# Stacking the two cross products of a forgetting head's scores into one 128-row matmul

## The chip, the cores and the metric

The kernel runs on all 8 cores of one Trainium2 chip as one program. Each core owns 256 of the 2,048 queries and computes every key and value it needs by itself; nothing is exchanged between cores. The metric is device time in microseconds (us) of the slowest core, lower is better.

## The reference, cut to what matters

One layer of a hybrid encoder: a wide input projection feeds a latent-attention branch (8 heads of 96 dimensions), a forgetting-attention branch (8 heads of 64 dimensions) and a state-space branch (32 groups), which are gated, projected and merged. The change touches only the scores of the forgetting branch:

```python
q = rmsnorm(fq.reshape(Bsz, S, FOX_HEADS, FOX_HEAD_DIM), q_norm)
k = rmsnorm(fk.reshape(Bsz, S, FOX_HEADS, FOX_HEAD_DIM), k_norm)
log_f = jax.nn.log_sigmoid(ff + b_f)
cum = jnp.cumsum(log_f, axis=1)
# in swept_attention, for a block of 128 queries
logits = jnp.einsum('bqhd,bkhd->bhqk', q, k) * scale + (c_q - c_k)
p = jax.nn.softmax(jnp.where(allowed, logits, -jnp.inf), axis=-1)
out = jnp.einsum('bhqk,bkhd->bqhd', p, v)
```

## The kernel before, in words

Four stages follow each other on each core: the core's own side (`own_side`, projections of its own 256 tokens), the key side (`ke_` buffers, keys and values of all 2,048 tokens, stored to scratch memory), `attend` (both attentions and the state-space branch) and `merge`. A barrier lies between stages.

Every product of two fp32 operands is made of three single-pass matmuls. Each operand x is split into a lead (x rounded to the fast fp32r format) and a rest (x less lead), and the product is lead·rest + rest·lead + lead·lead, summed in PSUM. The rest·rest term is dropped.

In `attend` the 16 heads run one after the other: 8 forgetting heads (`x` = 1, 64 rows of keys and queries, `dims[1]` = 64) and then 8 latent heads (`x` = 0, 96 rows). Keys lie transposed in `k_lead`/`k_rest` (rows by 2,048 keys), queries in `q_lead`/`q_rest` (rows by 256 queries), each in three buffers (`KB` = 3) that heads take in turn. The lead buffers have extra rows (`full`): 5 more for a forgetting head (a row of the negated row maximum, and rows of cumulative gates against rows of ones), so 69, and 2 more for a latent head, so 98.

- `load_keys(i)` on SP's queue: the DMAs of one head's keys, queries and gate rows, `loads[i]` of them, all counted on one semaphore `k_in[b]`. For head i+2 it is issued when all scores of head i-1 are done, in front of `load_values(i+1)`. TensorE waits for the whole set once, before the first `window` of the head. GpSimd also waits for head 0's set before it starts on the state-space inputs.
- `window(i, n)`, lines 1480 and 1483: the row maxima. Six matmuls of 512 keys per head with the lead parts only, a mask matmul (bf16, identity by mask) on four of them in a forgetting head; VectorE reduces each (line 1740). They are done one head ahead.
- `row(i)`, line 1490: the negated maxima of head i are turned into a row, which VectorE copies into `q_lead` (line 1752). There is one such copy per head, and this document uses it as a clock of the heads: for head i+1 it comes between the fifth and the last block of head i.
- `score(n)`, lines 1510 to 1512: a head's scores are made in 6 blocks with 16 key tiles of 128 keys: four tiles each with 256, 192, 128 and 64 query columns (the later keys are seen by fewer queries). Each tile takes the three matmuls; the last key tile of every four adds a mask matmul (line 1514).
- ScalarE takes two exponentials of a block (lines 1644 and 1645), VectorE makes the rest of the probabilities (line 1760).
- `weigh(n - 2)`, lines 1529 to 1531: values by probabilities, three matmuls of 128 rows and 66 weight columns per tile.
- `state_space(n)`: pieces of the state-space branch, handed out over the blocks with a period of 11 blocks, on all engines.

The order on TensorE is written out by hand: for each block score, windows of the next head, state-space pieces, row, weigh.

Of the kernel before, what the change touches and what calls it, by code (L numbers as in the profile page):

```python
# [22 lines left out]
P = 128  # L23
# [17 lines left out]
H = 8  # L41
Q_RANK, KV_RANK, ROPE, NOPE, HD = 256, 128, 32, 64, 64
# [1154 lines left out]
def attend(nc, a, keep):  # L1197
# [22 lines left out]
    dims = (MQ, HD)  # L1220
    full = (MQ + 2, HD + 5)
    heads = [(1, h) for h in range(H)] + [(0, h) for h in range(H)]
    loads = [8 if x else 6 for x, h in heads]
    arrived = [16 * sum(loads[i % KB:i + 1:KB]) for i in range(NH)]

    s_uses = [("window", 0, n) for n in range(len(WINDOWS))] + [("row", 0, 0)]
# [12 lines left out]
    def at_phase(n, ph):  # L1239

        i, rest = divmod(n - START - ph, PERIOD)
        return i if rest == 0 and 0 <= i < NB else None

    with ExitStack() as ctx:
        m = Mem(nc, ctx, "at")
        k_lead, k_rest = ([m.sb(f"k_{n}{b}", [P, S], F32R) for b in range(KB)] for n in ("lead", "rest"))
        q_lead, q_rest = ([m.sb(f"q_{n}{b}", [P, OWN], F32R) for b in range(KB)] for n in ("lead", "rest"))
# [59 lines left out]
        with nc.Block() as block:  # L1307
            @block.sync
            def _(sp):
                def load_values(i):  # L1310
                    if i >= 2:
                        sp.wait_ge(weighted, PB * (i - 1))
                    x, h = heads[i]
                    names = (("mv_lead", "mv_rest"), ("fv_lead", "fv_rest"))[x]
                    for dst, name in zip((v_lead[i % 2], v_rest[i % 2]), names):
                        sp.dma_start(dst[:, :, :].bitcast(F32), a[name][h]).then_inc(v_in[i % 2], 16)

                def load_keys(i):
                    x, h = heads[i]
                    b = i % KB  # L1320
                    if i >= KB:
                        sp.wait_ge(scored, PB * (i - KB + 1))
                    todo = []
                    if x:
                        todo += [(k_lead[b][0:HD, :], a["fk_lead"][h]), (q_lead[b][0:HD + 3, :], a["q_lead"][0:HD + 3, H + h, :])]
                        for n in range(2):

                            r = slice(HD + 1 + n, HD + 2 + n)
                            todo.append((k_lead[b][r, :].rearrange("o (t s) -> o t s", s=P), a["cum"][2 + n][:, h:h + 1, :].rearrange("t h s -> h t s")))
                            r = slice(HD + 3 + n, HD + 4 + n)  # L1330
                            own_sums = a["cum"][n][:, h:h + 1, :].rearrange("(j e) h s -> h j e s", e=4)[:, :, 3, CHUNK:]
                            todo.append((q_lead[b][r, :].rearrange("o (j s) -> o j s", s=CHUNK), own_sums))
                        todo += [(k_rest[b][0:HD, :], a["fk_rest"][h]), (q_rest[b][0:HD, :], a["q_rest"][0:HD, H + h, :])]
                    else:
                        todo += [(k_lead[b][0:NOPE, :], a["mn_lead"][h]), (k_lead[b][NOPE:MQ, :], a["mp_lead"][h]),
                                 (q_lead[b][0:full[0], :], a["q_lead"][0:full[0], h, :])]
                        todo += [(k_rest[b][0:NOPE, :], a["mn_rest"][h]), (k_rest[b][NOPE:MQ, :], a["mp_rest"][h]),
                                 (q_rest[b][0:MQ, :], a["q_rest"][0:MQ, h, :])]
                    assert len(todo) == loads[i]
                    for n, (dst, src) in enumerate(todo):  # L1340
                        if i < KB and n == 2:
                            sp.wait_ge(ones_set, i + 1)
                        sp.dma_start(dst.bitcast(F32), src).then_inc(k_in[b], 16)

                def store_blocks(i):

                    sp.wait_ge(k_ready, i + 1)
                    sp.wait_ge(shifted, 16 * i)
                    sp.dma_start(a["toep"].rearrange("s c n -> c s n"), k_windows).then_inc(k_stored, 16)

                def load_blocks(i):
                    sp.wait_ge(k_stored, 16 * (i + 1))
                    sp.wait_ge(ss_done, i)
                    sp.dma_start(toep[:, :, :, :].rearrange("p s g o -> p (s g o)"), a["toep"].rearrange("s c n -> (s c) n")).then_inc(shifted, 16)


                load_keys(0)
                sp.dma_start(key_rows[MQ:P, :], a["key_rows"]).then_inc(rows_in, 16)
                load_values(0)
                load_keys(1)  # L1360
                sp.dma_start(par[:, :], a["par"]).then_inc(par_in, 16)
                load_keys(2)
                load_values(1)

                sp.dma_start(keep["w_glu"][:, :, :], a["s5_w_glu"]).then_inc(keep["glu_in"], 16)
                sp.dma_start(keep["b_glu"][:, :], a["s5_b_glu"]).then_inc(keep["glu_in"], 16)
                for n in range(PB, NB_):
                    i, b = divmod(n, PB)
                    if b == 0 and i + 2 < NH:
                        load_keys(i + 2)  # L1370
                    if b == LAG and i + 1 < NH:
                        load_values(i + 1)
                    for ph, work in ((6, store_blocks), (7, load_blocks)):
                        if at_phase(n, ph) is not None:
                            work(at_phase(n, ph))
# [81 lines left out]
            def _(pe):  # L1457
# [36 lines left out]
                def score(n):  # L1494
                    i, b = divmod(n, PB)
                    x, h = heads[i]
                    kts, j0 = BLOCKS[b]
                    width = OWN - j0 * CHUNK
                    kl, kr, ql, qr = (t[i % KB] for t in (k_lead, k_rest, q_lead, q_rest))
                    qs = slice(j0 * CHUNK, OWN)  # L1500
                    if b == 0:
                        pe.wait_ge(row_ready, i + 1)
                    if n >= ST:
                        pe.wait_ge(lead_ready, n - ST + 1)
                    for e, kt in enumerate(kts):
                        ks = slice(kt * P, (kt + 1) * P)
                        out = st_ps[n % ST][:, e * width:(e + 1) * width]
                        r, f = dims[x], full[x]
                        diagonal = x == 1 and kt % 4 == 3
                        nc.tensor.matmul(out, kl[0:r, ks], qr[0:r, qs], start=True, stop=False)  # L1510
                        nc.tensor.matmul(out, kr[0:r, ks], ql[0:r, qs], start=False, stop=False)  # L1511
                        ins = nc.tensor.matmul(out, kl[0:f, ks], ql[0:f, qs], start=False, stop=not diagonal)  # L1512
                        if diagonal:
                            ins = nc.tensor.matmul(out[:, 0:CHUNK], ident_b[:, :], maskT[:, :], start=False, stop=True)  # L1514
                    ins.then_inc(scored, 1)
# [103 lines left out]
                for n in range(NB_ + LAG):  # L1619
                    i, b = divmod(n, PB)  # L1620
                    if n < NB_:
                        score(n)
                    if i + 1 < NH:
                        for w in WIN_AT.get(b, ()):
                            window(i + 1, w)
                    state_space(n)
                    if b == PB - 2 and i + 1 < NH:
                        row(i + 1)
                    if n >= LAG:
                        weigh(n - LAG)  # L1630
                    if b == LAG + 1 and 1 <= i < NH:
                        turn_y(i - 1)
# [562 lines left out]
```

## Time and profile before

| | |
|---|---|
| median of 2 runs | 1262.49 us (1252.69 to 1272.29) |
| the profiled execution | 1263.69 us, span of its slowest core (core 6) 1262.0 us |
| TensorE matmul busy | 1061.8 us, 84% of the span |
| TensorE weight load busy | 869.6 us, 69% |
| VectorE busy | 649.3 us, 51% |
| ScalarE busy | 456.7 us, 36% |
| GpSimd busy | 285.6 us, 23% |

The profile shows one execution. PE is the TensorE matmul row, PEld its weight loads, which can run under a matmul; DVE is VectorE, ACT ScalarE, POOL GpSimd, SPq the queue of SyncE that issues DMAs. The ends of matmuls are modelled and overlap, so for TensorE the distance between two starts is what counts, not the duration. The granted clock is TensorE's, as a share of 2.4 GHz: 0.50 is the lower of its two levels (1.2 GHz).

### The profile page before, as it was taken

The numbers are of one execution on the slowest core, as the hardware profiler recorded it, in microseconds if no ns is written. First come the engines' busy times: TensorE is split into PE (matmuls) and PEld (weight loads), VectorE is DVE, ScalarE is ACT, GpSimd is POOL, SyncE is SP. The second block draws the span as 40 slices with busy tenths as digits, with TensorE's granted clock in tenths as the row PEclk, the third lists the DMA queues.
The fourth block names the chain that finished last, engine by engine and source line by source line (L and its number), as shares of the span: only waits on it lengthen the run. The fifth ranks groups of instructions, "written<-read, shape, count | busy, mean of one in ns | idle before, by whom it ended". The sixth has DMA issues, their size and how long they took to land. (4 is left out here: it accounts for less than half of the span.)

```text
span 1262.0 us, 14152 instructions; the slowest of 8 cores (1228.3 to 1262.0 us)
## 1 busy us (share of the span) xinstructions
PE 1061.8 (84%) x5018; PEld 869.6 (69%) x5018; DVE 649.3 (51%) x1383; ACT 456.7 (36%) x803; POOL 285.6 (23%) x276
## 2 busy tenths in 40 slices
PE   3979856996797779888992279999999999999798
PEld 2857645784576568776882157777777887888687
DVE  2688627433333333333453233756454787796383
ACT  4466446322222222223241214242424345535350
POOL 2104712000000000001000233353333347350000
PEclk9989886997898888777885556566555767778788
DMA  7847666599999999999999843433445466441760
GB/s 202 252 140 223 209 216 192 118 92 105 132 174 85 97 160 141 111 95 160 118 85 107 189 147 90 93 95 81 97 100 116 104 150 170 125 108 52 259 258 34
DMA packets 150438, 172.98 MB, mean 137 GB/s; under 512 B 74248, under 2 KB 120720, under 8 KB 145440
## 3 DMA queue, kind: packets, MB, share of 16 engines
q1 hardware_dynamic: 146224, 157.22, 68.7%
q0 software_dynamic: 4144, 14.86, 3.9%
q8 instruction: 40, 0.66, 0.2%
q14 instruction: 30, 0.25, 0.1%
HBM read 116.67 MB, written 55.38 MB: 136 GB/s over the span
## 5 line engine op out<-in xcount | busy, mean ns | idle before, releaser
L1644 ACT ACTIVATE at_probs<-at_st 128x512 f32<-128x512 f32 (+1 forms) x96 | 50.6, 527 | 245.1 <-PE at_st L1514 124.6
L1740 DVE TENSOR_REDUCE at_chunk_max<-at_s 128x1 f32<-128x512 f32 x96 | 65.0, 690 | 130.0 <-PE at_s L1480 67.2
L824 POOL TENSOR_TENSOR ke_x_rest<-key_xT,ke_x_lead 128x1024 fp32r<-128x1024 f32 x16 | 38.3, 2392 | 403.7 <-ACT ke_x_lead L925 403.7
L1030 DVE TENSOR_SCALAR ke_stat<-ke_stat 128x1 f32<-128x1 f32 x16 | 2.4, 152 | 233.0 <-ACT ke_junk L930 233.0
L113 PE MATMUL ow_blk<-ow_w_rest,ow_x_lead 128*128 128x512 f32 (+1 forms) x176 | 73.2, 416 | 35.6 <-DVE ow_w_rest L508 35.6
L1510 PE MATMUL at_st<-at_q_rest,at_k_lead 64*128 64x128 f32 (+7 forms) x256 | 98.2, 383 | 1.0 <-DVEq L1754 1.0
L1512 PE MATMUL at_st<-at_q_lead,at_k_lead 69*128 69x128 f32 (+7 forms) x256 | 97.7, 381 | 0.0
L1511 PE MATMUL at_st<-at_q_lead,at_k_rest 64*128 64x128 f32 (+7 forms) x256 | 87.1, 340 | 0.0
L1480 PE MATMUL at_s<-at_k_lead,at_q_lead 69*128 69x512 f32 (+1 forms) x96 | 50.3, 575 | 40.7 <-DMA at_q_rest<-scratch_q_rest 36.0
L1529 PE MATMUL at_o<-at_p_lead,at_v_rest 128*66 128x256 f32 (+3 forms) x256 | 84.1, 337 | 0.4 <-issue 0.2
L1760 DVE TENSOR_TENSOR at_p_rest<-at_probs,at_p_lead 128x512 fp32r<-128x512 f32 (+1 forms) x96 | 76.9, 802 | 7.5 <-ACT at_p_lead L1645 6.1
L508 DVE SCALAR_TENSOR_TENSOR ow_w_rest<-ow_w_raw,gain,ow_w_lead 128x512 fp32r<-128x512 f32 (+1 forms) x88 | 59.9, 742 | 35.7 <-ACT ow_w_lead L424 35.5
L1510 PEld LDWEIGHTS at_st<-at_q_rest,at_k_lead 64*128 64x128 f32 (+1 forms) x256 | 62.2, 243 | 18.3 <-issue 9.4
L1512 PEld LDWEIGHTS at_st<-at_q_lead,at_k_lead 69*128 69x128 f32 (+1 forms) x256 | 62.6, 244 | 15.8 <-issue 8.2
L1530 PE MATMUL at_o<-at_p_rest,at_v_lead 128*66 128x256 f32 (+3 forms) x256 | 73.2, 294 | 0.0
L1531 PE MATMUL at_o<-at_p_lead,at_v_lead 128*66 128x256 f32 (+3 forms) x256 | 73.0, 293 | 0.0
L114 PE MATMUL ow_blk<-ow_w_lead,ow_x_lead 128*128 128x512 f32 (+1 forms) x176 | 71.4, 406 | 0.0
L115 PE MATMUL ow_blk<-ow_w_lead,ow_x_rest 128*128 128x512 f32 (+1 forms) x176 | 71.2, 405 | 0.0
L424 ACT ACTIVATE ow_w_lead<-ow_w_raw,gain 128x512 fp32r<-128x512 f32 (+1 forms) x88 | 55.6, 694 | 42.8 <-DMA ow_w_raw<-in_w_own 32.4
L925 ACT ACTIVATE ke_x_lead<-key_xT 128x1024 fp32r<-128x1024 f32 x16 | 16.9, 1058 | 144.0 <-DMA key_xT<-in_xT 137.1
L113 PEld LDWEIGHTS ow_blk<-ow_w_rest,ow_x_lead 128*128 128x128 f32 x176 | 36.0, 204 | 45.2 <-DVE ow_w_rest L508 23.6
L1511 PEld LDWEIGHTS at_st<-at_q_lead,at_k_rest 64*128 64x128 f32 (+1 forms) x256 | 66.9, 261 | 0.0
(402 smaller groups left out, 2906.6 us busy)
## 6 DMA issues: line engine op xcount, KB each, us to landing
ow_w_raw<-in_w_own SPq DMA_DIRECT2D x40, 512.0 KB, 6.4
me_w_raw<-in_w_mix SPq DMA_DIRECT2D x10, 1024.0 KB
key_xT<-in_xT SPq DMA_DIRECT2D x16, 512.0 KB, 7.7
ke_x_tok<-in_x SPq DMA_DIRECT2D x16, 512.0 KB
key_w<-in_w_key SPq DMA_DIRECT2D x24, 256.0 KB, 5.0
scratch_fv_lead<-ke_fv_lead SPq DMA_DIRECT2D x16, 264.0 KB, 13.4
scratch_fv_rest<-ke_fv_rest SPq DMA_DIRECT2D x16, 264.0 KB, 15.0
scratch_mv_lead<-ke_mv_lead SPq DMA_DIRECT2D x16, 264.0 KB, 9.7
```

The source lines that it names most:

```text
L113: nc.tensor.matmul(out, v[0](k), w[1](k), start=first and k == 0, stop=False)
L114: nc.tensor.matmul(out, v[0](k), w[0](k), start=False, stop=False)
L115: ins = nc.tensor.matmul(out, v[1](k), w[0](k), start=False, stop=last and k == blocks - 1)
L508: ins = v.scalar_tensor_tensor(out=w_rest[:, n % RING, k, 0:width], in0=w_raw[:, n % RING, k, 0:width], scalar=gain[:, row:row + 1], in1=w ...
L1510: nc.tensor.matmul(out, kl[0:r, ks], qr[0:r, qs], start=True, stop=False)
L1511: nc.tensor.matmul(out, kr[0:r, ks], ql[0:r, qs], start=False, stop=False)
L1512: ins = nc.tensor.matmul(out, kl[0:f, ks], ql[0:f, qs], start=False, stop=not diagonal)
L1529: nc.tensor.matmul(out, v_rest[i % 2][:, kt, :], p_lead[:, n % RING, ps], start=kt == 0, stop=False)
L1530: nc.tensor.matmul(out, v_lead[i % 2][:, kt, :], p_rest[:, n % RING, ps], start=False, stop=False)
L1531: ins = nc.tensor.matmul(out, v_lead[i % 2][:, kt, :], p_lead[:, n % RING, ps], start=False, stop=kt == NT - 1)
L1740: v.tensor_reduce(chunk_max[r, i % 2, t, w:w + 1], s_ps[use % 2][r, :], AX.X, ALU.max).then_inc(s_out, 1)
L1760: tt(p_rest[:, n % RING, 0:cols], probs[:, n % RING, 0:cols], p_lead[:, n % RING, 0:cols].bitcast(F32), ALU.subtract).then_inc(rest_ready, 1)
```

## The change

The buffers `k_rest` and `q_rest` have 128 partitions, of which a forgetting head used 64. Now the keys' lead is loaded into rows 0 to 63 of `k_rest` and the keys' rest into rows 64 to 127; opposite to them `q_rest` gets the queries' rest in rows 0 to 63 and the queries' lead in rows 64 to 127. One matmul over all 128 rows then gives lead·rest + rest·lead. The third matmul (69 rows) and the latent heads are as before. A forgetting head loads 10 pieces instead of 8; `k_lead` and `q_lead` are still loaded.

```diff
-    loads = [8 if x else 6 for x, h in heads]
+    loads = [10 if x else 6 for x, h in heads]
...
-                        todo += [(k_rest[b][0:HD, :], a["fk_rest"][h]), (q_rest[b][0:HD, :], a["q_rest"][0:HD, H + h, :])]
+                        todo += [(k_rest[b][0:HD, :], a["fk_lead"][h]), (q_rest[b][0:HD, :], a["q_rest"][0:HD, H + h, :]),
+                                 (k_rest[b][HD:P, :], a["fk_rest"][h]), (q_rest[b][HD:P, :], a["q_lead"][0:HD, H + h, :])]
...
-                        nc.tensor.matmul(out, kl[0:r, ks], qr[0:r, qs], start=True, stop=False)
-                        nc.tensor.matmul(out, kr[0:r, ks], ql[0:r, qs], start=False, stop=False)
+                        if x:
+                            nc.tensor.matmul(out, kr[:, ks], qr[:, qs], start=True, stop=False)
+                        else:
+                            nc.tensor.matmul(out, kl[0:r, ks], qr[0:r, qs], start=True, stop=False)
+                            nc.tensor.matmul(out, kr[0:r, ks], ql[0:r, qs], start=False, stop=False)
```

## Rows read from the trace of the kernel before

**Rows 1.** Span and granted clock of the slowest core.

```profile
core 6: 1262.0 us, clock 0.760
```

**Rows 2.** VectorE's timeline, core 6: start, duration of the per-head row copies.

```profile
751.56 0.42 DVE L1752 CAST at_q_lead<-at_s 1x256 fp32r<-1x256 f32 x1 [4.16 <-PE at_s L1490]
...
983.12 0.43 DVE L1752 CAST at_q_lead<-at_s 1x256 fp32r<-1x256 f32 x1
...
1147.52 0.43 DVE L1752 CAST at_q_lead<-at_s 1x256 fp32r<-1x256 f32 x1
```

**Rows 3.** Busy time per stretch, core 6: both kinds of heads; clock, DMA share, GB/s.

```profile
751.60:983.10 231.50, 231.50 (x1036) 181.35 (x1034) 125.87 (x216) 79.81 (x145) 88.88 (x64) 0.60 0.40 93
983.10:1147.50 164.40, 155.27 (x1022) 138.06 (x1021) 126.16 (x216) 78.91 (x145) 78.90 (x55) 0.74 0.54 131
```

**Rows 4.** The second of these stretches on core 3.

```profile
983.10:1147.50 164.40, 148.93 (x1091) 132.54 (x1091) 133.29 (x238) 82.51 (x154) 80.12 (x55) 0.87 0.56 134
```

**Rows 5.** TensorE's timeline, core 6: forgetting scores, 128 columns, lower clock.

```profile
747.83 0.47 PE L1510 MATMUL at_st<-at_q_rest,at_k_lead 64*128 64x128 f32 x1
748.11 0.41 PE L1511 MATMUL at_st<-at_q_lead,at_k_rest 64*128 64x128 f32 x1
748.45 0.47 PE L1512 MATMUL at_st<-at_q_lead,at_k_lead 69*128 69x128 f32 x1
748.85 0.47 PE L1510 MATMUL at_st<-at_q_rest,at_k_lead 64*128 64x128 f32 x1
```

**Rows 6.** The same with 256 columns, lower clock: two first matmuls.

```profile
954.48 0.58 PE L1510 MATMUL at_st<-at_q_rest,at_k_lead 64*128 64x256 f32 x1
...
955.71 0.58 PE L1510 MATMUL at_st<-at_q_rest,at_k_lead 64*128 64x256 f32 x1
```

**Rows 7.** The same with 192 columns, upper clock: two first matmuls.

```profile
964.92 0.38 PE L1510 MATMUL at_st<-at_q_rest,at_k_lead 64*128 64x192 f32 x1
...
965.69 0.39 PE L1510 MATMUL at_st<-at_q_rest,at_k_lead 64*128 64x192 f32 x1
```

**Rows 8.** Latent heads' scores: 256 columns lower clock, then 64 columns upper clock.

```profile
990.14 0.41 PE L1512 MATMUL at_st<-at_q_lead,at_k_lead 98*128 98x256 f32 x1
990.36 0.41 PE L1510 MATMUL at_st<-at_q_rest,at_k_lead 96*128 96x256 f32 x1
...
1053.37 0.30 PE L1512 MATMUL at_st<-at_q_lead,at_k_lead 98*128 98x64 f32 x1
1053.50 0.30 PE L1510 MATMUL at_st<-at_q_rest,at_k_lead 96*128 96x64 f32 x1
```

**Rows 9.** Clock of the stretches of rows 5 and 8.

```profile
747.80:750.70 2.90, 2.90 (x10) 2.28 (x9) 0.00 (x0) 0.00 (x0) 0.00 (x0) 0.50 0.07 23
...
989.90:991.00 1.10, 1.10 (x7) 1.10 (x6) 0.00 (x0) 0.00 (x0) 0.00 (x0) 0.50 1.03 223
...
1053.20:1054.70 1.50, 1.50 (x15) 1.50 (x13) 0.70 (x2) 0.40 (x1) 1.42 (x2) 0.81 0.14 27
```

**Rows 10.** TensorE's weight loads around a 128-row mask and a 69-row window.

```profile
765.41 0.15 PEld L1514 LDWEIGHTS at_st<-at_maskT,at_ident_b 128*128 128x128 bf16 x1
765.41 0.35 PEld L1480 LDWEIGHTS at_s<-at_k_lead,at_q_lead 69*128 69x128 f32 x1
```

**Rows 11.** The window's matmul and two with 66 weight columns, lower clock.

```profile
765.50 0.78 PE L1480 MATMUL at_s<-at_k_lead,at_q_lead 69*128 69x512 f32 x1
...
766.14 0.30 PE L1530 MATMUL at_o<-at_p_rest,at_v_lead 128*66 128x64 f32 x1
766.25 0.30 PE L1531 MATMUL at_o<-at_p_lead,at_v_lead 128*66 128x64 f32 x1
```

**Rows 12.** TensorE's two waits for loads at the start of `attend`.

```profile
715.28 0.76 PE L1480 MATMUL at_s<-at_k_lead,at_q_lead 69*128 69x512 f32 x1 [27.60 <-DMA at_q_rest<-scratch_q_rest]
...
733.28 0.80 PE L1480 MATMUL at_s<-at_k_lead,at_q_lead 69*128 69x512 f32 x1 [8.36 <-DMA at_q_rest<-scratch_q_rest]
```

**Rows 13.** Busy time per stretch: the loads of heads 1 and 2.

```profile
710.00:730.00 20.00, 7.83 (x18) 4.29 (x18) 5.04 (x9) 7.87 (x6) 3.58 (x5) 0.50 1.03 251
```

## The prediction

> **What bounds the kernel now.** I read the cores first: the slowest, core 6, sets the time at 1262.0 us [rows 1]. The profiled execution took 1263.69 us, 1.2 us above the median of 1262.49, so sums against it need no correction. The page's chain of waits ends in `merge` and says little of the middle, so I asked for busy time by stretch. The heads are told apart by the one VectorE copy that each has [rows 2]: from 751.6 to 983.1 us seven forgetting heads pass, 33.1 us each; from 983.1 to 1147.5 us seven latent heads, 23.5 us each. In the first stretch TensorE is busy 231.5 of 231.5 us at a mean granted clock of 0.60, VectorE only 125.9 [rows 3]. So TensorE alone sets the pace of the forgetting heads, and a microsecond taken from it there is one off the end. In the latent heads it is busy 155.3 of 164.4 at 0.74, nearly the bound, with VectorE at 77%.
>
> Then the timeline of TensorE. A forgetting tile of 128 columns takes 748.85 - 747.83 = 1.02 us from first matmul to first matmul [rows 5], one of 256 columns 1.23 [rows 6], both at the lower clock [rows 9]. The mean width is 160 columns, so the mean tile takes 1.02 + 0.21 x 32/128 = 1.07 us. Latent tiles do the same number of matmuls with more rows, and each follows the one before after 0.22 us with 256 columns at the lower clock (256 columns at 1.2 GHz are 0.213) and after 0.13 us with only 64 columns at 0.81 [rows 8, 9]. Three of those are 0.64 us, against 1.07. Rows are free; what costs the forgetting heads is something else: each of their matmuls of 64 rows stands next to one of 69. The latent heads (96, 96, 98) load weights under the running matmul, the forgetting heads wait for them.
>
> **The floor of one matmul.** With 66 weight columns and 64 moving ones, matmuls stand 0.11 us apart at the lower clock [rows 11], twice 66 cycles. For 128 weight columns that makes 256 cycles, 0.213 us; at the upper clock 0.133, as the 64-column latent scores show [rows 8, 9]. So every score matmul of up to 256 columns costs 256 cycles once its load is hidden. No row has a 64-column score at the lower clock in hidden form: 0.11 bounds it from below [rows 11], 0.22 from above [rows 8]; I take 0.213, since the same load has just that ratio at the upper clock.
>
> **The change, part by part.**
>
> *Scores.* 128 tiles (16 in each of 8 heads) go from three matmuls to two, of 128 and 69 rows. I cost the two as latent matmuls, 2 x 0.213 = 0.43 us. Whether a 69-row load hides beside a 128-row matmul is seen at the mask: the load of the 69-row window starts at 765.41, together with the 128-row mask [rows 10], and its matmul starts 0.09 us later [rows 11], less than one load. Saved per tile at the lower clock 1.07 - 0.43 = 0.64 us, per head 10.3. At the upper clock a 192-column tile takes 0.77 us [rows 7]; less 32 columns twice at about 1.95 GHz that is 0.74 for the mean tile, against 2 x 0.133: 0.47 saved, 7.5 per head. A mean clock of 0.60 between 0.50 and 0.81 is a third of the time, or 43% of the work, at the upper level, so with this mix a head saves 0.57 x 10.3 + 0.43 x 7.5 = 9.1 us and takes 24.0.
>
> *The clock.* It need not stay at 0.60. In the latent heads, whose columns stream without gaps, it is 0.74 [rows 3] and on core 3 0.87 [rows 4]; forgetting heads become like them. Priced as a latent head less its 16 third matmuls (16 x 0.145 us at 0.74, 2.3), plus some 0.7 us for the masks, a head takes 23.5 - 2.3 + 0.7 = 21.9 us. VectorE limits it from below: 18.0 us of work per head [rows 3], and even at clock 0.87 it is never over 81% busy (133.3 of 164.4 us, rows of core 3) [rows 4], which gives 22.2. Between 21.9 and 24.0 I take 23.0. Seven heads: 231.5 - 161.0 = 70.5 us.
>
> *The other sixteen tiles.* Twelve of head 0 lie before the first copy, four of head 7 behind the last. The first two of head 0 stand ahead of a wait for head 1's loads that ends at 733.28 [rows 12] and save nothing. The other 14 x 0.64 = 9.0 us.
>
> *Loads.* Each forgetting head loads 512 KB of keys and 64 KB of queries more, 0.59 MB. At the start TensorE waits for them twice, for head 0 until 715.28 and for head 1 until 733.28 [rows 12], and from 710 to 730 us the DMA engines are full, moving 251 GB/s [rows 13]. Both heads' extra, 1.18 MB, puts the second wait off by 4.7 us, which is on the path (bounds: nothing, if it fits into a gap, and twice that at half the rate). GpSimd's start waits for head 0's set too, 2.3 us later, with no batch due before block 5. Later the loads are issued a whole head ahead. The DMA share is 0.40 at 93 GB/s [rows 3], 3.1 MB per head; 3.7 MB in 23.0 us is 160 GB/s, a share of 0.7. SP issues two DMAs more per head, some 1.2 us, ahead of `load_values` and the state-space stores; these wait in SP's queue, which is idle most of the time, and the values are used two blocks later. I cost this at nothing; without that cover it would be 1.2 us per head.
>
> **Sum.** 1263.7 - 70.5 - 9.0 + 4.7 = 1188.9, so 1189 us, 5.8% less.
>
> The Trainium skill (TensorE: Matmul & The Clock Gate, section LDWEIGHTS) has a weight load take its columns over 1.2 GHz, 107 ns for 128. The trace disagrees: 0.133 us at clock 0.81 and, for 66 columns, 0.11 at the lower clock, where that rule has 0.055. By it a new tile would cost about 0.29 us at the lower clock, 2.1 us less per head; with some 1.5 in the mix of clocks, the sum would come to about 1177 (an estimate); I go by the rows.
>
> **Rivals.**
>
> *A load not hidden between 128 and 69 rows.* Then only the middle matmul goes: 0.34 us at the lower clock (748.11 to 748.45) [rows 5], about 0.30 in the mix, 4.8 us per head. Seven heads save 34, the rest 5, less 4.7: 1229 us. For it: 64 beside 69 rows does cost. Against: rows 10 and 11. The Trainium skill (TensorEngine Tiling (Array Packing), sections Tiling Modes and Key Properties) says that up to 64 rows the array is tiled by rows and changing the mode drains it; 69 and 128 rows are both the untiled mode, which speaks against this rival too. Chance 8%.
>
> *The clock falls to 0.50 throughout the forgetting heads.* Fewer matmuls and gaps where VectorE is waited for could do it. A head of today would be 33.1 x 0.60/0.50 = 39.7 us, less 10.3 is 29.4. Seven save 26, the rest 9, less 4.7: 1233 us. Against it: 0.74 to 0.87 in the latent heads [rows 3, 4]. Chance 7%.
>
> *VectorE or the hand-offs of the state-space pieces hold a head at 27 us or more.* Seven save 43 or less: from 1216 up to no change. The latent heads at 23.5 with the same pieces speak against it; 6%.
>
> *Slower: loads too slow.* Every forgetting head needs 3.7 MB before the next can begin. If no more could be moved than the 93 GB/s of now [rows 3], a head would take 40 us: 8 x 7 more, 1320 us. It ends above 1264 from a rate under 3.7 MB / 33.1 us = 112 GB/s. Against it: the DMA share was only 0.40 at those 93 GB/s, and 251 were moved with the same kind of load [rows 13]. Chance 3%.
>
> **From cases to numbers.** The forecast (heads of 20 to 26 us) has 76%; its ends are 1189 - 21 = 1168 and 1189 + 21 = 1210. The range reaches up over the hidden-load rival and down a little for runs that differ by 0.8% either way: 1163 to 1228. This kernel's measurement tells about 2% from no change, that is below 1237 and above 1288. Faster by over 2%: the forecast's 0.76, and of the cases that end close to 1237 the larger part of the unhidden load (0.06 of 0.08) and about half of the other two (0.04 and 0.03), 0.89 in all. Their remainder is the same, 0.08; slower 0.03.
>
> **What would show it.** Copies of `q_lead` 22 to 24 us apart in the forgetting heads instead of 33; two score matmuls per tile 0.21 apart at the lower clock and 0.13 at the upper, whatever their width; 128 of them fewer; a mean clock over 0.65 there; the wait for head 1's loads ending some 5 us later; latent heads unchanged. It is wrong if the 69-row load shows bare beside the 128-row matmul, if VectorE is over 85% busy, or if waits for loads appear before later windows.

## The result, and the profile after

| | kernel before | changed kernel |
|---|---|---|
| median | 1264.9 us (1252.69 to 1278.86, 10 runs) | 1191.85 us (1185.47 to 1205.82, 11 runs) |
| ratio | | 0.944, 95% interval 0.9384 to 0.9496 |
| profiled execution, span of its slowest core | 1263.69 us, 1262.0 us (core 6) | 1196.78 us, 1195.1 us (core 7) |

The predicted 1189 us lies 3 us under the median. A second series, on another chip, gave 1165.85 us against 1240.53 for the kernel before, a ratio of 0.9479 (0.9414 to 0.9543). Whatever the kernel, in some executions the four cores of one die (half of the chip) have a lower clock and take longer; medians and ranges include these executions, the ratios leave them out.

The page of the changed kernel, busy time by engine and TensorE's clock in 40 slices (tenths of full speed), and below it the clock line of the page before.

```profile
span 1195.1 us, 13912 instructions; the slowest of 8 cores (1175.4 to 1195.1 us)
...
PE 922.4 (77%) x4890; PEld 767.9 (64%) x4890; DVE 654.5 (55%) x1383; ACT 454.8 (38%) x803; POOL 288.8 (24%) x276
...
PEclk9989986899879978997899755578789978889788
```

```profile
PEclk9989886997898888777885556566555767778788
```

TensorE has 4890 matmuls where it had 5018: the 128 that the change removes. Its busy time fell by 139 us; VectorE's hardly moved. The ten slices in a row at 5 or 6 in the clock line before are down to three.

The heads of the slowest core, told apart by the same copy as in [rows 2] (VectorE's timeline, core 7):

```profile
765.32 0.42 DVE L1756 CAST at_q_lead<-at_s 1x256 fp32r<-1x256 f32 x1
...
925.25 0.43 DVE L1756 CAST at_q_lead<-at_s 1x256 fp32r<-1x256 f32 x1
...
1080.70 0.43 DVE L1756 CAST at_q_lead<-at_s 1x256 fp32r<-1x256 f32 x1
```

Busy time per stretch of the changed kernel, core 7, columns as in [rows 3]: the seven forgetting heads, the seven latent ones, and two short stretches for the clock.

```profile
765.32:925.25 159.93, 136.63 (x940) 117.91 (x939) 128.74 (x216) 79.18 (x147) 92.39 (x65) 0.82 0.70 167
925.25:1080.70 155.45, 140.57 (x1009) 125.40 (x1008) 124.64 (x216) 77.83 (x143) 79.25 (x55) 0.84 0.55 134
783.30:784.30 1.00, 1.00 (x12) 1.00 (x10) 0.66 (x3) 0.07 (x1) 0.00 (x0) 1.00 1.05 383
763.20:764.40 1.20, 1.20 (x8) 1.20 (x7) 1.20 (x2) 0.00 (x0) 1.20 (x2) 0.50 0.92 220
```

The same stretches of the kernel before on the same core:

```profile
750.20:981.20 231.00, 231.00 (x1050) 181.74 (x1049) 126.26 (x217) 79.92 (x145) 89.25 (x64) 0.60 0.40 93
981.20:1142.00 160.80, 151.43 (x1009) 134.99 (x1009) 125.97 (x217) 78.88 (x146) 78.67 (x55) 0.75 0.56 134
```

A forgetting head went from 33.0 to 22.8 us. TensorE is no longer busy all the time there (85%), and neither is any other engine (VectorE 80%): of a head, TensorE is busy for 19.5 us and waits for 3.3. On the other cores heads went from 29.2 to 33.1 us down to 22.4 to 23.2; the slower cores of before gained most, and all are now alike.

TensorE's timeline of the changed kernel, core 7: new tiles of 128 and of 64 columns at the lower clock, then of 128 at the upper.

```profile
763.24 0.41 PE L1512 MATMUL at_st<-at_q_rest,at_k_rest 128*128 128x128 f32 x1
763.45 0.41 PE L1516 MATMUL at_st<-at_q_lead,at_k_lead 69*128 69x128 f32 x1
763.67 0.41 PE L1512 MATMUL at_st<-at_q_rest,at_k_rest 128*128 128x128 f32 x1
...
766.38 0.40 PE L1512 MATMUL at_st<-at_q_rest,at_k_rest 128*128 128x64 f32 x1
766.60 0.40 PE L1516 MATMUL at_st<-at_q_lead,at_k_lead 69*128 69x64 f32 x1
766.81 0.40 PE L1512 MATMUL at_st<-at_q_rest,at_k_rest 128*128 128x64 f32 x1
...
783.64 0.27 PE L1512 MATMUL at_st<-at_q_rest,at_k_rest 128*128 128x128 f32 x1
783.75 0.28 PE L1516 MATMUL at_st<-at_q_lead,at_k_lead 69*128 69x128 f32 x1
783.86 0.27 PE L1512 MATMUL at_st<-at_q_rest,at_k_rest 128*128 128x128 f32 x1
```

Starts are 0.21 to 0.22 us apart at granted clock 0.50, for 128 and for 64 columns alike, and 0.11 at 1.00. A tile of 128 columns takes 0.43 us, where it took 1.02 [rows 5].

TensorE's two waits for loads at the start of `attend` in the changed kernel, core 7 (the wait in brackets):

```profile
731.88 0.77 PE L1481 MATMUL at_s<-at_k_lead,at_q_lead 69*128 69x512 f32 x1 [35.23 <-DMA at_q_rest<-scratch_q_lead]
...
752.81 0.79 PE L1481 MATMUL at_s<-at_k_lead,at_q_lead 69*128 69x512 f32 x1 [12.60 <-DMA at_q_rest<-scratch_q_lead]
```

On this core they were 32.83 and 9.44 us before; the means over the eight cores went from 29.5 and 8.4 us to 33.1 and 12.2. On seven of the eight cores TensorE now waits for loads once more, which the kernel before does nowhere: before the windows of head 3 on six cores (0.6 to 4.4 us) and before those of head 2 on two (0.4 and 1.6 us). The longest is on core 3:

```profile
776.42 0.80 PE L1481 MATMUL at_s<-at_k_lead,at_q_lead 69*128 69x512 f32 x1 [4.39 <-DMA at_q_rest<-scratch_q_lead]
```

**Where the 58.5 us between the two profiled spans of core 7 went.** Seven forgetting heads -71.0; head 0, between its own copy and the next one, -3.9; the stretch of the latent heads -5.3; the part behind the last copy +2.8; and the part ahead of head 0's copy +19.0. Of these 19.0 the loads' wait is 2.4 and 16.6 is the stage that makes the keys, whose code is the same in both kernels: it ended at 680.1 us before and at 696.7 after, and on the slowest cores of the executions profiled here anywhere from 667 to 710. So two single executions understate the change; the medians above do not have this.

### The profile page after: what moved, and what is told of

Same layout as the page of the kernel before. It is cut to its first block and busy times, and to the rows that moved or that the text cites. A ratio compares the mean times of both kernels' runs of the same rounds, so it can differ in the third digit from the quotient of the medians.

```text
span 1195.1 us, 13912 instructions; the slowest of 8 cores (1175.4 to 1195.1 us)
## 1 busy us (share of the span) xinstructions
PE 922.4 (77%) x4890; PEld 767.9 (64%) x4890; DVE 654.5 (55%) x1383; ACT 454.8 (38%) x803; POOL 288.8 (24%) x276
## 5 line engine op out<-in xcount | busy, mean ns | idle before, releaser
L1764 DVE TENSOR_TENSOR at_p_rest<-at_probs,at_p_lead 128x512 fp32r<-128x512 f32 (+1 forms) x96 | 81.4, 848 | 6.3 <-ACT at_p_lead L1649 4.7
L1533 PE MATMUL at_o<-at_p_lead,at_v_rest 128*66 128x256 f32 (+3 forms) x256 | 75.7, 308 | 5.6 <-issue 2.8
L1516 PE MATMUL at_st<-at_q_lead,at_k_lead 69*128 69x128 f32 (+7 forms) x256 | 76.0, 308 | 0.0
L1534 PE MATMUL at_o<-at_p_rest,at_v_lead 128*66 128x256 f32 (+3 forms) x256 | 66.8, 273 | 0.0
L1535 PE MATMUL at_o<-at_p_lead,at_v_lead 128*66 128x256 f32 (+3 forms) x256 | 66.6, 272 | 0.0
L1481 PEld LDWEIGHTS at_s<-at_k_lead,at_q_lead 69*128 69x128 f32 (+1 forms) x96 | 21.2, 236 | 64.8 <-issue 35.6
L113 PE MATMUL ke_u<-ke_w_rest,ke_x_lead 128*128 128x512 f32 x128 | 59.8, 467 | 2.7 <-DVE ke_w_rest L1025 2.7
L113 PE MATMUL ke_k<-ke_w_rest,ke_x_lead 128*128 128x512 f32 x128 | 51.7, 404 | 7.8 <-DVE ke_w_rest L1025 7.8
L1516 PEld LDWEIGHTS at_st<-at_q_lead,at_k_lead 69*128 69x128 f32 (+1 forms) x256 | 57.2, 224 | 0.1
L113 PE MATMUL ke_v<-ke_w_rest,ke_x_lead 128*128 128x512 f32 x128 | 52.8, 413 | 5.1 <-DVE ke_w_rest L1025 5.1
```

What stands on the lines that cost most here:

```text
L113: nc.tensor.matmul(out, v[0](k), w[1](k), start=first and k == 0, stop=False)
L1481: ins = nc.tensor.matmul(bank[:, :], q_lead[i % KB][0:full[x], t * P:(t + 1) * P], k_lead[i % KB][0:full[x], w * CH:(w + 1) * CH], start=T ...
L1533: nc.tensor.matmul(out, v_rest[i % 2][:, kt, :], p_lead[:, n % RING, ps], start=kt == 0, stop=False)
L1534: nc.tensor.matmul(out, v_lead[i % 2][:, kt, :], p_rest[:, n % RING, ps], start=False, stop=False)
L1535: ins = nc.tensor.matmul(out, v_lead[i % 2][:, kt, :], p_lead[:, n % RING, ps], start=False, stop=kt == NT - 1)
L1764: tt(p_rest[:, n % RING, 0:cols], probs[:, n % RING, 0:cols], p_lead[:, n % RING, 0:cols].bitcast(F32), ALU.subtract).then_inc(rest_ready, 1)
```

## The experiments

Two questions: is it the mix of 64 and 69 rows that cost the time, or the number of matmuls; and what holds a head at 22 us now. Distances were read at the lower clock, where not said otherwise. "Head" is the mean time of the seven forgetting heads of a core, and a range goes over the eight cores. The first four kernels shared one chip, the next three a second, the last three a third, so times are compared through their ratios.

**1. Three matmuls, none of 64 rows.** The kernel before, with one row of zeros more in each cross product.

```diff
-                        r, f = dims[x], full[x]
+                        r, f = (MQ, HD + 1)[x], full[x]
...
+                for b in range(KB):
+                    for dst, cols in ((k_rest[b], S), (q_rest[b], OWN)):
+                        src = ident[HD:MQ, 0:1].to_broadcast([MQ - HD, cols])
+                        ts(dst[HD:MQ, :], src, 0.0, 0.0, ALU.mult, ALU.add).then_inc(zeros_set, 1)
```

> The kernel before with its three matmuls per forgetting tile, but the two cross products take 65 rows instead of 64; the added row is zero on the rest side, so the sums stay the same. No load is added. Theory M (loads of weights stand bare because matmuls of 64 rows stand beside one of 69): all three now follow each other like the latent heads', 0.213 us apart at the lower clock, 0.64 per tile instead of 1.07, and the clock of the forgetting heads rises over 0.70; a head takes about 24 us and the kernel 1195 to 1212 us. Rival N (the time goes with the number of matmuls): no change, 1265 us. Rival W (rows cost time): slightly slower than before.

Measured: 1178.58 us against 1246.38, ratio 0.9471 (0.9373 to 0.9569); heads 24.2 to 25.9 us (expected: about 24, and a ratio of 0.945 to 0.958, which is 1195 to 1212 of 1265 us). Windows and timeline of core 3 (the timeline at 256 columns):

```profile
742.70:918.00 175.30, 158.11 (x1056) 139.81 (x1056) 128.84 (x216) 79.22 (x147) 89.34 (x64) 0.77 0.54 127
...
748.54 0.41 PE L1511 MATMUL at_st<-at_q_rest,at_k_lead 65*128 65x256 f32 x1
748.75 0.41 PE L1512 MATMUL at_st<-at_q_lead,at_k_rest 65*128 65x256 f32 x1
748.97 0.41 PE L1513 MATMUL at_st<-at_q_lead,at_k_lead 69*128 69x256 f32 x1
```

With 65 rows in the place of 64, and zeros written once into the added rows, matmuls of 256 columns follow each other after 0.21 us; three cost 0.64 where they cost 1.23 [rows 6]. The same number of matmuls with more rows takes 5% less time.

**2. Two matmuls, of 64 and 69 rows.** The kernel before without the middle one.

```diff
-                        nc.tensor.matmul(out, kr[0:r, ks], ql[0:r, qs], start=False, stop=False)
+                        if not x:
+                            nc.tensor.matmul(out, kr[0:r, ks], ql[0:r, qs], start=False, stop=False)
```

> The kernel before without its middle matmul in the forgetting heads (the product of the keys' rest and the queries' lead is left out): two matmuls per tile, of 64 and 69 rows. Theory M: both loads stay bare, a tile takes about 0.73 us at the lower clock instead of 1.07 and the clock stays near 0.60: about 1230 us. Rival N: as fast as the changed kernel or faster, 1185 to 1192 us, since it has the same 128 matmuls fewer and no added loads.

Measured: 1217.93 us against 1246.38, ratio 0.9785 (0.9629 to 0.9941); heads 28.5 to 29.6 us. Windows and timeline of core 5:

```profile
734.20:939.50 205.30, 196.06 (x937) 149.76 (x936) 126.28 (x216) 80.44 (x147) 88.36 (x64) 0.70 0.46 105
...
758.45 0.47 PE L1510 MATMUL at_st<-at_q_rest,at_k_lead 64*128 64x128 f32 x1
758.85 0.47 PE L1513 MATMUL at_st<-at_q_lead,at_k_lead 69*128 69x128 f32 x1
759.26 0.47 PE L1510 MATMUL at_st<-at_q_rest,at_k_lead 64*128 64x128 f32 x1
```

Each matmul stands 0.40 to 0.41 us after the one before, almost twice the 0.21 of the changed kernel, which has just as many. The clock of the heads was 0.68 to 0.73, better than the expected 0.60. By the median the smaller number of matmuls gives 2.2% of the 5.6%, but the interval, from few executions, reaches from 0.6 to 3.7%; the heads tell it better. Against 29.1 to 33.9 us with the three matmuls of before on the same chip (experiment 4) they became some 2.5 us shorter on the mean, against some 9 by the change.

**3. Three matmuls, all of 64 rows.** The counter-test: if 64 rows were slow in themselves, this would be no better than before.

```diff
-                        ins = nc.tensor.matmul(out, kl[0:f, ks], ql[0:f, qs], start=False, stop=not diagonal)
+                        third = (kl[0:r, ks], qr[0:r, qs]) if x else (kl[0:f, ks], ql[0:f, qs])
+                        ins = nc.tensor.matmul(out, *third, start=False, stop=not diagonal)
```

> The kernel before with three matmuls of 64 rows per forgetting tile (the third repeats the operands of the first, so the product of the leads and the gate rows are left out). If only the change from 64 to 69 rows costs (M, in its strict form), all three follow each other 0.213 us apart: 1195 to 1212 us. Rival F: a matmul of 64 rows never has its weights loaded under a running matmul, whatever stands beside it: the tile takes three loads and three matmuls bare, 3 x (0.213 + 0.13) = 1.04 us at the lower clock, and the time stays at 1255 to 1265 us. The distance between the two 64-row matmuls of before, 0.28 us with 128 columns against 0.107 for the columns alone, speaks for something of F.

Measured: 1199.16 us against 1246.38, ratio 0.9638 (0.9512 to 0.9763); heads 26.2 to 28.7 us. Timeline of core 6:

```profile
757.11 0.47 PE L1510 MATMUL at_st<-at_q_rest,at_k_lead 64*128 64x128 f32 x1
757.38 0.41 PE L1511 MATMUL at_st<-at_q_lead,at_k_rest 64*128 64x128 f32 x1
757.60 0.41 PE L1513 MATMUL at_st<-at_q_rest,at_k_lead 64*128 64x128 f32 x1
757.81 0.41 PE L1510 MATMUL at_st<-at_q_rest,at_k_lead 64*128 64x128 f32 x1
```

Inside a run of them the distance is 0.21, so 64 rows are not slow; only the first one behind another kind takes longer (0.27). What costs is the change between the two kinds. Here it is left where a run of tiles begins and ends and at the masks of 128 rows, and the mean head is 2.3 us longer than with 65 rows. The time lies above the expected 0.945 to 0.958 for the same reason.

**4. The added loads alone.** The kernel before with the two loads and `loads = 10`, into rows that no matmul reads.

```diff
-    loads = [8 if x else 6 for x, h in heads]
+    loads = [10 if x else 6 for x, h in heads]
...
+                                 (k_rest[b][HD:P, :], a["fk_lead"][h]), (q_rest[b][HD:P, :], a["q_lead"][0:HD, H + h, :])]
```

> The kernel before with the two added loads per forgetting head into the unused rows 64 to 127, and its matmuls unchanged. By the prediction's term for loads: the two waits at the start end 4 to 6 us later in all and nothing else changes, 1269 to 1271 us. Rival: the loads are hidden everywhere, 1265 us. Rival: they also delay later heads, over 1275 us with waits for loads before later windows.

Measured: 1249.82 us against 1246.38, ratio 1.0096 (0.9999 to 1.0193), so at most 2%, and not told from nothing. The two waits on core 6:

```profile
702.34 0.77 PE L1481 MATMUL at_s<-at_k_lead,at_q_lead 69*128 69x512 f32 x1 [30.25 <-DMA at_q_rest<-scratch_q_lead]
...
723.18 0.79 PE L1481 MATMUL at_s<-at_k_lead,at_q_lead 69*128 69x512 f32 x1 [11.20 <-DMA at_q_rest<-scratch_q_lead]
```

On core 6 they were 27.60 and 8.36 [rows 12]; over the eight cores the means rose by 2.8 and 1.7, some 4.4 us together. Before later windows there was no wait.

**5. Windows that wait for fewer loads.** The changed kernel with a semaphore of its own for the four loads that the windows do not read, and with head 1's leads issued ahead of head 0's values.

```diff
+    loads_r = [4 if x else 3 for x, h in heads]
...
-                load_keys(0)
+                load_keys(0, 0)
                 sp.dma_start(key_rows[MQ:P, :], a["key_rows"]).then_inc(rows_in, 16)
+                load_keys(0, 1)
+                load_keys(1, 0)
                 load_values(0)
-                load_keys(1)
+                load_keys(1, 1)
...
+                        pe.wait_ge(r_in[i % KB], arrived_r[i])
```

> The changed kernel, with a head's loads counted on two semaphores: the windows wait for the six pieces of the leads and gates only, the scores for the four stacked pieces; at the start the leads of head 1 are loaded ahead of head 0's values. If the start is bound by loads, as the prediction's term has it: the wait for head 0 ends some 4 us earlier and the wait for head 1 (11 to 13 us in the changed kernel) shrinks by 5 to 9, 8 to 12 us in all: a ratio of 0.935 to 0.938 to the kernel before where the changed kernel has 0.944. Rival (other waits take its place: the row copy, ScalarE's wait, the values): no change from the changed kernel.

Measured: 1187.86 us against 1270.19, ratio 0.9498 (0.9425 to 0.9572): no gain that shows over the changed kernel's 0.944 and 0.9479. TensorE's waits for loads on core 4:

```profile
728.31 0.77 PE L1489 MATMUL at_s<-at_k_lead,at_q_lead 69*128 69x512 f32 x1 [29.17 <-DMA at_q_lead<-scratch_cum]
...
744.38 0.79 PE L1489 MATMUL at_s<-at_k_lead,at_q_lead 69*128 69x512 f32 x1 [7.74 <-DMA at_q_lead<-scratch_cum]
...
762.16 0.80 PE L1489 MATMUL at_s<-at_k_lead,at_q_lead 69*128 69x512 f32 x1 [3.88 <-DMA at_q_lead<-scratch_cum]
```

Both waits did get shorter, each by some 4 us on the mean over the cores, and head 0 with the second (19.6 to 21.8 us from its copy to the next, against 24 to 27). But a wait before head 2 came up on all cores (0.8 to 4.0 us), and the heads took 22.6 to 23.8 us where they took 22.4 to 23.2: seven times 0.7 is some 5 us back. From the start of the first wait to the end of the forgetting heads this is 5.0 us less than in the first profile of the changed kernel and 1.6 less than in its second (experiment 8). So a part of the wait was moved and a part may be gained, too little for these intervals.

**6. Less work for VectorE.** The changed kernel with `p_rest` computed in its first 64 columns only.

```diff
                     dve.wait_ge(lead_ready, n + 1)
+                    cols = CHUNK
                     tt(p_rest[:, n % RING, 0:cols], probs[:, n % RING, 0:cols], p_lead[:, n % RING, 0:cols].bitcast(F32),
```

> The changed kernel with less work for VectorE: of each block's rest of the probabilities only the first 64 columns are computed, the others stay zero (part of that product is left out). VectorE has some 3.5 to 4 us less per head; TensorE's work is the same. If VectorE and what it hands over hold the heads at 22 to 23 us, a forgetting head falls to 20 to 21 us, a latent head to about 20, and the kernel by 25 to 40 us against the changed one. Rival (TensorE alone still sets the pace, as before the change): a head stays at 22 to 23 us and the time within 5 us.

Measured: 1167.42 us against 1270.19, ratio 0.9339 (0.9219 to 0.9459); the interval overlaps the changed kernel's. Both kinds of heads on core 4:

```profile
777.60:927.80 150.20, 130.92 (x938) 114.01 (x936) 108.52 (x216) 78.85 (x147) 87.00 (x65) 0.84 0.72 172
927.80:1070.20 142.40, 129.47 (x1010) 115.93 (x1009) 105.96 (x216) 77.53 (x143) 74.53 (x55) 0.92 0.63 151
```

VectorE has 2.9 us less to do per forgetting head and 2.7 per latent one, and heads shrank by some 1.2 us (forgetting, 21.0 to 21.8) and 1.6 (latent), less than expected. But it is not TensorE's waiting that shrank: in the seven forgetting heads it waits for 20.6 us (mean over the cores) where it waited for 21.5, while its busy time went from 136.8 to 128.4 us for the same matmuls, at a clock of 0.86 where it was 0.81. So most of this gain is a better clock. Whether that comes from VectorE's work or from the zeros that many of the matmuls of `weigh` now read, no run shows.

**7. Two matmuls, of 128 and 64 rows.** The changed kernel with the edit of experiment 3. If the gain came from fewer matmuls or from the stacked buffer, it would stay.

> The changed kernel with 64 rows instead of 69 in the second matmul of a forgetting tile (it takes the operands of rows 0 to 63 of the old first one, so the product of the leads and the gate rows are left out). Number of matmuls and loads are those of the changed kernel, only the array's row setting alternates again. Theory M: both weight loads of a tile stand bare, matmuls 0.3 to 0.45 us apart at the lower clock, a forgetting head takes 28 to 29 us and the kernel 40 to 50 us more than the changed one. Rival (the gain came from the number of matmuls): within 5 us of the changed kernel.

Measured: 1239.89 us against 1270.19, ratio 0.9837 (0.9492 to 1.0182); heads 26.7 to 29.0 us. Windows and timeline of core 5 (256 and 64 columns):

```profile
777.70:975.60 197.90, 187.72 (x943) 143.50 (x941) 127.60 (x216) 80.13 (x147) 88.63 (x64) 0.74 0.55 125
...
763.90 0.58 PE L1517 MATMUL at_st<-at_q_rest,at_k_lead 64*128 64x256 f32 x1
764.40 0.58 PE L1512 MATMUL at_st<-at_q_rest,at_k_rest 128*128 128x256 f32 x1
...
779.69 0.42 PE L1512 MATMUL at_st<-at_q_rest,at_k_rest 128*128 128x64 f32 x1
780.04 0.42 PE L1517 MATMUL at_st<-at_q_rest,at_k_lead 64*128 64x64 f32 x1
780.39 0.42 PE L1512 MATMUL at_st<-at_q_rest,at_k_rest 128*128 128x64 f32 x1
```

Five rows less in the second matmul, and 0.21 us becomes 0.35 with 64 columns, 0.46 with 192 and 0.50 to 0.52 with 256. With the 0.40 of experiment 2 for 128 columns, that is each time one load (0.213 us) and the matmul's own columns at 1.2 GHz (0.05 to 0.21 us) one after the other, and 0.08 us on top: the load stands bare. Most of the gain of the heads is gone, though the first matmul, the buffer and the loads are those of the change. The time itself, with its wide interval, would not show that.

**8 and 9. The changed kernel and the one with 65 rows, again, on one chip.**

> The changed kernel once more, on the same chip as the next two, for a comparison side by side: 0.944 of the kernel before, within 0.006.

> The kernel before with 65 rows in the cross products, once more beside the changed kernel. It has the third matmul (a head 2 us longer, 24.8 against 22.7) but not the added loads (about 5 us at the start): 8 x 2 - 5, so some 10 us slower than the changed kernel, 0.95 to 0.955. Rival: the third matmul is free because VectorE holds the heads, then it is as fast or 5 us faster.

Measured: 1165.85 us, ratio 0.9479 (0.9414 to 0.9543), and 1180.43 us, ratio 0.9576 (0.9491 to 0.9661). Mean head 22.4 against 25.0 us. The third matmul is worth 7 x 2.6 = 18 us, less the loads that only the changed kernel has (TensorE's two waits at the start are 32.5 and 11.6 us on the mean against 28.5 and 8.8): 14.6 us of difference between the medians, 10 expected. The intervals of the two ratios overlap a little.

**10. VectorE's work moved to ScalarE.** The changed kernel, with the square and the 1 - 2x of the state-space waves on ScalarE.

```diff
+                    nc.scalar.activation(cos_t[:, :, :], cos_t[:, :, :], ACT.Square).then_inc(waves_ready, 1)
...
+                    nc.scalar.activation(cos_t[:, :, :], cos_t[:, :, :], ACT.Identity, scale=-2.0, bias=one[:, :]).then_inc(waves_ready, 1)
...
-                    st.then(tt(cos_t[:, :, :], cos_t[:, :, :], cos_t[:, :, :], ALU.mult))
-                    st.then(ts(cos_t[:, :, :], cos_t[:, :, :], -2.0, 1.0, ALU.mult, ALU.add))
```

> The changed kernel with the two VectorE steps that make 1 - 2 x^2 of the cosine table (3.5 us per batch of the state-space branch, 1.75 per head) done by ScalarE as a square and a scaled sum. If VectorE's work holds the heads, as the run with the shortened rest indicates (4 us less work gave 1.2 to 1.6 us per head), a head gets 0.5 to 0.7 us shorter, the kernel 8 to 11 us: a ratio of 0.935 to 0.938. Rival (ScalarE's longer step at the block where it stands delays the exponentials behind it): no gain.

Measured: 1164.9 us beside the changed kernel's 1165.85, ratio to before 0.9457 (0.9401 to 0.9512). Both kinds of heads on core 5, its slowest:

```profile
733.40:892.10 158.70, 138.19 (x941) 120.31 (x940) 114.16 (x208) 87.67 (x155) 86.22 (x65) 0.80 0.68 163
892.10:1043.40 151.30, 134.32 (x1010) 119.34 (x1008) 110.96 (x208) 84.48 (x149) 75.11 (x55) 0.89 0.57 141
```

VectorE is down to 72% and 73% of the stretch, yet the mean head only went from 22.4 to 22.2 us and the latent one from 21.9 to 21.7. So VectorE's sum of work by itself does not seem to hold a head, though it is not excluded that ScalarE's added work, the rival of the expectation, ate up a gain. TensorE's waits say where the time is. On core 7 of the changed kernel, in its seven forgetting heads (microseconds in all, times, longest):

```profile
PE at_st L1512 <- DVEq L1758: 6.3, 2, 3.2
PE at_b L1583 <- DVE at_drive L1785: 5.1, 3, 2.4
PE at_s L1481 <- DVE at_chunk_max L1744: 5.0, 4, 2.6
PE at_a L1583 <- DVE at_drive L1785: 3.8, 2, 2.8
```

The first is the wait for the row copy, the second and fourth are for pieces of the state-space branch (`drive`), the third is for the maxima of a window. On the mean over the cores TensorE waits for 21.5 us, 3.1 per head: 7.7 for `drive`, 6.3 for the row copy, 3.2 for the maxima, and only 0.6 for `p_rest`. In experiment 10 against experiment 8 the wait for `drive` went from 7.8 to 3.4 us, but those for the maxima and `p_rest` went from 2.9 and 1.2 to 5.3 and 3.0, and the whole from 23.0 to 21.5. So a head of 22.7 us is 19.5 of TensorE's own work and 3.1 of waits, most of them for VectorE at four places of a written-out order; shortening one moved the wait to the next. Which change would remove them no run shows.

## Why the prediction was right, and where it was not

**What was slow.** The step that 64 rows beside 69 leave the weight load bare, and that rows as such are free, is shown from four sides: 65 rows repair it without removing a matmul (1), 64 and 69 keep it with one matmul less (2), 64 among themselves are free of it (3), and the change loses most of its gain in the heads as soon as its second matmul has 64 rows (7). That it is the load which stands bare is read from the distances, which are a load and the matmul's own columns one after the other (7); why 0.08 us stand on top stays open. The Trainium skill (TensorEngine Tiling (Array Packing), sections Tiling Modes and Key Properties) has up to 64 rows as a row-tiled mode and a drain at each change of mode; the trace agrees, with 0.40 against 0.21 us per matmul in experiment 2 and the border between 64 and 65 rows in experiment 1.

**The price of a tile.** Two matmuls of 0.213 us at the lower clock, whatever the width, were measured as 0.21 to 0.22. The value that had to be chosen, for 64 columns at the lower clock, was right at its upper bound. At the upper clock the 0.133 was a row at granted clock 0.81; rows of the changed kernel are also at 1.00, and there it is 0.11, again 256 cycles. This step was too dear by that at full clock. The Trainium skill's rule of columns over 1.2 GHz (TensorE: Matmul & The Clock Gate, section LDWEIGHTS), 107 ns for 128, is met at a granted clock of 1.00 and missed at 0.50, where it takes twice that; the estimate of 1177 us built on it was the worse of the two.

**The heads.** 23.0 us each and 70.5 us in all were predicted; 22.8 and 71.0 were measured on the slowest core. The direction of both bounds was right: 24.0 at the old mix of clocks was too high, because the clock rose from 0.60 to 0.82, and 22.2, read from VectorE's share in latent heads, was close. But the reason given for the lower bound does not hold as it stands: VectorE is at the predicted share (80%, 78% expected), and taking 2.2 us per head from it moved the head by 0.1 to 0.2 (10). Its row 4 was also cut at core 6's times; core 3's own seven latent heads took 157.0 us at 0.86 with VectorE at 80%, which would give 22.4. That the middle of the bounds, 23.0, fell within 0.2 us is in part luck.

**The rivals.** None came at the size that was priced. The 69-row load is hidden beside the 128-row matmul; the clock rose; the DMA share went to 0.70 at 167 GB/s (0.7 at 160 predicted) and did not hold up the heads as a whole. But a sign that the prediction had named for being wrong did appear: waits for loads before later windows, 0.4 to 4.4 us once or twice on seven of eight cores. The step "later the loads are issued a whole head ahead", costed at nothing, cost 1.8 us on the mean, 2.8 in the profile of experiment 8 and none on the slowest core.

**The loads at the start.** 4.7 us were predicted, all in the second wait. On core 7 it is 2.4 in the first and 3.2 in the second; some 1.3 of the latter is head 0's shorter work ahead of it, as the wait grows by what the work ahead shrinks. Over the eight cores the means rose by 3.6 and 3.8 us, which is 6.1 by the same working. Experiment 4, where that work is unchanged, gives 4.4. So the size held roughly, and its place was only half right.

**The other tiles.** 9.0 us for 14 tiles were 6.4 in head 0 and 2.6 in the stretch of the latent heads. Head 0's stretch got 3.9 shorter with 3.2 of a longer wait in it, so 7.1 without it, near the 6.4.

**The latent heads.** "Latent heads unchanged" failed on the two cores that had been slowest. The stretch fell by 5.3 us on core 7 and by 10.6, from 164.4 to 153.8, on core 6, of which the four tiles of head 7 explain 2.6. On these cores the clock there was 0.75 and 0.74 and a latent head took 23.0 and 23.5 us. On the other six it was 0.82 to 0.86 with heads of 22.2 to 22.4 us already, and the stretch fell by 1.3 to 3.2 us, about the four tiles: there the step held. Now all cores have 22.0 to 22.2 us at 0.84 to 0.87. Over the profiles, the 16 cores with the three matmuls of before took 155.1 to 164.4 us for this stretch; those of all other kernels with the same work in latent heads took 148.8 to 155.5. So some of the changed forgetting heads seem to leave a better clock to the code behind them, worth up to 8 us on the slowest core, which is argued from these rows and was not tested. It is not the alternation of 64 rows and more by itself: experiments 2 and 7 still have it, with TensorE busy for 94 to 96% of the forgetting heads instead of nearly all, and their latent heads took 21.3 to 22.2 us.

**The sum.** 70.5 + 9.0 - 4.7 = 74.8 us predicted, against 73.05 between the medians. The latent heads gave more and something unnamed gave less: on core 7 the part behind the last copy took 2.8 us more. Terms of this size, and the place where the stage ahead ends, differ as much from execution to execution (1185 to 1206 us for the changed kernel), so that the sum came within 3 us is luck; that it came within some 10 is the working.

## What to carry to other kernels

Be wary of matmuls of up to 64 rows in turn with larger ones: read the distances between starts, and where a short contraction costs more than a long one, try to pad it by a zero row to 65 before building anything larger. That one row gave 4 to 5% here; stacking two products into one matmul gave another 1%, at the price of loads. When the bound engine is relieved by a third, look first for what bounds next: here the heads stopped at 22 to 23 us, and a busy share of 80% on the next engine did not by itself name the cause; the list of what TensorE waits for said more.

## What the runs showed of the hardware

- Matmuls with 128 weight columns of fp32r whose loads are hidden stand 256 cycles of the granted clock apart: 0.21 us at 0.50 with 64, 128 and 256 moving columns, 0.13 at 0.81 and 0.11 at 1.00 with 64 (at 1.00 also with 128). With 66 weight columns it is half of that (0.11 at 0.50, [rows 11]), so the floor goes with the columns of the load. Matmuls of 64 rows reach it too, as long as their neighbours are of the same kind (experiment 3).
- The border is between 64 and 65 rows. Where the two kinds alternate, the distance at the lower clock is a load, the matmul's own columns and 0.08 us: 0.35, 0.40, 0.46 and 0.51 us with 64, 128, 192 and 256 columns, against 0.21.
- With the same three matmuls per tile and no stalls between them (experiment 1) the clock of the forgetting heads was 0.74 to 0.82, against 0.58 to 0.73 with stalls (the kernel before and experiment 4); with two matmuls it was 0.80 to 0.82. In the kernel before TensorE was busy by the profile's count for 231.0 of 231.0 us on core 7, at a mean clock of 0.60.
